# The last unit of a retention layer, written out, with the output projection's first step begun inside it

**Trace summary.** One profiled execution on the slowest core, in us unless ns is written; L12 is line 12 of the kernel. 1 busy time (PEld: TensorE's weight loads), 2 busy tenths in 40 slices (PEclk: granted clock), 3 DMA queues, 4 the chain that ended last, 5 costly groups with the idle time before them and its releaser, 6 DMA issues. The chain is left out here.

```text
span 1224.7 us, 22632 instructions
## 1 busy us (share of the span) xinstructions
PE 1151.9 (94%) x8550; PEld 1077.5 (88%) x8550; DVE 765.8 (63%) x1047; ACT 590.6 (48%) x953; POOL 251.8 (21%) x475
## 2 busy tenths in 40 slices
PE   6999999998999999899988998799999989999998
PEld 5999999798999999799976665799997889999997
DVE  4585743538878843686635778557536378788434
ACT  5446642454766644432343334255515556655533
POOL 5001000210764530000000111001002106655400
PEclk9999999998999999899999999799999989999999
DMA  9747563843455455554437999748739434544441
GB/s 243 213 140 275 192 221 138 344 150 103 143 167 171 129 159 165 179 172 158 130 125 252 305 364 351 240 161 303 240 127 372 128 115 151 171 161 130 139 146 60
DMA packets 177594, 233.74 MB, mean 191 GB/s; under 512 B 5406, under 2 KB 153258, under 8 KB 177520
## 3 DMA queue, kind: packets, MB, share of 16 engines
q1 hardware_dynamic: 159504, 170.21, 42.9%
q0 software_dynamic: 17760, 62.42, 14.2%
q10 hardware_dynamic: 256, 0.07, 0.0%
HBM read 207.50 MB, written 25.16 MB: 190 GB/s over the span
## 5 line engine op out<-in xcount | busy, mean ns | idle before, releaser
L377 DVE TENSOR_TENSOR wl<-raw,wh 128x2048 fp32r<-128x2048 f32 (+2 forms) x144 | 308.6, 2143 | 256.4 <-ACT wh L374 256.1
L460 PE MATMUL ps<-hh,wh 128*128 128x288 f32 x1376 | 412.7, 300 | 13.0 <-DVE wl L377 4.1
L460 PE MATMUL ps<-hl,wh 128*128 128x288 f32 x1376 | 408.1, 297 | 0.0
L460 PE MATMUL ps<-hh,wl 128*128 128x288 f32 x1376 | 406.9, 296 | 0.0
L374 ACT ACTIVATE wh<-raw 128x2048 fp32r<-128x2048 f32 (+3 forms) x144 | 258.6, 1796 | 271.1 <-PE ps L460 249.2
L460 PEld LDWEIGHTS ps<-hh,wh 128*128 128x128 f32 x1376 | 260.2, 189 | 16.1 <-issue 10.6
L460 PEld LDWEIGHTS ps<-hh,wl 128*128 128x128 f32 x1376 | 261.2, 190 | 0.0
L460 PEld LDWEIGHTS ps<-hl,wh 128*128 128x128 f32 x1376 | 260.6, 189 | 0.2
L460 PE MATMUL ps<-aH,wh 128*128 128x288 f32 x352 | 104.5, 297 | 0.0
L460 PE MATMUL ps<-aL,wh 128*128 128x288 f32 x352 | 103.8, 295 | 0.0
L460 PE MATMUL ps<-aH,wl 128*128 128x288 f32 x352 | 103.6, 294 | 0.0
(11 more groups left out here) (325 smaller groups left out, 1925.1 us busy)
## 6 DMA issues: line engine op xcount, KB each, us to landing
raw<-w_ffn_up SPq DMA_DIRECT2D x44, 1024.0 KB, 5.1
ring<-cache_mem_k POOLq DMA_DIRECT2D x16, 1024.0 KB, 7.2
raw<-w_in_odd SPq DMA_DIRECT2D x16, 1024.0 KB, 5.3
raw<-state_retention SPq DMA_DIRECT2D x16, 1024.0 KB, 7.2
out<-raw POOLq DMA_DIRECT2D x16, 1024.0 KB, 6.4
raw<-w_ffn_down SPq DMA_DIRECT2D x16, 768.0 KB, 4.9
raw<-w_in_even SPq DMA_DIRECT2D x10, 1024.0 KB, 7.6
raw<-w_ffn_down SPq DMA_DIRECT2D x16, 640.0 KB, 4.3
```

The costliest lines, as they stand in the source:

```text
L377: e.tensor_tensor(wl[:, c % 2, 0:kn, :], src, wh[:, c % 2, 0:kn, :].bitcast(F32), ALU.subtract).then_inc(lo_ready, 1)
L460: mm = pe.matmul(out, lhsT, rhs, start=(kc == 0 and n_k == 0 and n == 0), stop=(kc == g.nk - 1 and n_k == kn - 1 and n == 2))
```

**Timings so far.**

| | us |
|---|---|
| median of 3 runs | 1225.99 (1224.89 to 1230.02) |
| profiled execution, its time | 1226.41 |
| its span | 1224.7 |
| PE (matmul) busy | 1151.9 (94%) |
| DVE (VectorE) busy | 765.8 (63%) |
| ACT (ScalarE) busy | 590.6 (48%) |

**Computes.**

```python
def retention_block(q, k, v, s_prev, log_g):
    ...
    scores = jnp.einsum('bihd,bjhd->bhij', q, k) * dmat[None]
    o = jnp.einsum('bhij,bjhe->bihe', scores, v)
    o = o + jnp.einsum('bihd,bhde->bihe', q, s_prev) * q_decay[None, :, :, None]
    s_new = jnp.exp(log_g * L)[None, :, None, None] * s_prev + jnp.einsum('bjhd,bjhe->bhde', k * k_decay[None, :, :, None], v)
    return o, s_new

def odd_mixer(o, h, s_prev, pos):
    ...
    z = h @ w_in_odd[o]                       # 1024 -> q 1024, k 1024, v 2048, g 2048
    r, s_new = retention(q, k, v, s_prev.astype(f32), log_g)
    mu = jnp.mean(r, axis=-1, keepdims=True)
    var = jnp.mean(jnp.square(r - mu), axis=-1, keepdims=True)
    r = ((r - mu) * lax.rsqrt(var + EPS)).reshape(B, T, nv).astype(h.dtype)
    out = (jax.nn.silu(g) * r) @ w_out_odd[o]  # 2048 -> 1024
```

**Change tried.** Units 0 to 6 stay in the loop and unit 7 is written out on PE, ScalarE and VectorE. In it the sample rows are normed, turned (into bank 5) and gated before the prompt rows of the unit, and before its second to eighth state update; the conversions of earlier gated rows to high and low parts are spread among these steps. PE begins the first output-projection chunk when heads 0 and 1 are complete (`rg_lo` at 5 of 10), and puts the last four outer products between its matmuls. The first step takes its four chunks in the order (half 0, rows 0 to 1023), (half 1, rows 0 to 1023), (half 0, rows 1024 to 2047), (half 1, rows 1024 to 2047) in place of one half after the other; the loads and the splits follow that order. The prompt rows of unit 7 are turned in the middle of the second chunk.

```diff
-                    src = w[r0 * P:(r0 + kn) * P, bass.ds(cols[idx // g.nk], CW)] \
+                    half = idx // g.nk
+                    if g is G["out", 1] and (i, idx) == (0, 2):
+                        half, r0 = 0, 8
+                    src = w[r0 * P:(r0 + kn) * P, bass.ds(cols[half], CW)] \
                         .rearrange("(t p) n -> p t n", p=P)
...
             g = G["in", 1] if m < 8 else G["out", 1]
-            col = g.cols(GATE_STEP + m // 2, m % 2) if m < 8 else g.cols(0, 0)
-            r0 = 0 if m < 8 else (m - 8) * 8
-            return g.w[r0 * P:(r0 + 8) * P, col:col + CW].rearrange("(t p) n -> p t n", p=P)
+            col = g.cols(GATE_STEP + m // 2, m % 2) if m < 8 else g.cols(0, m - 8)
...
+        def finished(g, i, idx):
+
+            if g is G["out", 1] and isinstance(i, int) and i == 0:
+                return {2: 0, 3: 1}.get(idx)
+            return idx // g.nk if idx % g.nk == g.nk - 1 else None
+
         def tiles_ready(e, g, i, half, j):
 
-            c = g.first + half * g.nk + g.nk - 1
+            c = g.first + max(idx for idx in range(g.per) if finished(g, i, idx) == half)
...
                 for idx in range(g.per):
-                    if idx % g.nk == g.nk - 1:
-                        evac(i, idx // g.nk)
-                    if not (last and idx >= g.per - hold) and not done:
+                    if finished(g, i, idx) is not None:
+                        evac(i, finished(g, i, idx))
+                    if not (last and idx >= g.per - hold) and not done and idx >= skip:
...
-            run(act, g, True, evac, 0, 1)
+            run(act, g, True, evac, 0, 1, skip=g is G["out", 1])
...
-            for n, (h, c) in enumerate(UNITS):
-                if n == 7:
-                    for k in range(6):
-                        high(k)
+            def silus(h):
+                for e in range(4 * h, 4 * h + 4):
+                    act.wait_ge(s("z_ready"), CREDIT + 32 + e + 1)
+                    act.activation(gS[:, e, :], gS[:, e, :], ACT.Silu).then_inc(s("silu"), 1)
+                act.activation(small[:, 7:8], eps_col, ACT.Sqrt)
+
+            def rows_root(n):
+                act.wait_ge(s("ro_mv"), n + 1)
+                act.activation(small[:, 12:13], small[:, 11:12], ACT.Sqrt, bias=eps_col).then_inc(s("ro_root"), 1)
+
+            def sample_high(dh, h):
+                act.wait_ge(s("rg_ready"), 7)
+                act.activation(sample_gates(dh), sample_rows(h), ACT.Copy).then_inc(s("rg_hi"), 1)
+
+            for n, (h, c) in enumerate(UNITS[:7]):
                 if c == 0:
                     act.wait_ge(s("S_ps"), 2 * n + 2)
                     if h:
                         act.wait_ge(s("S2_ready"), 2 * h)
                     act.activation(S1[:], ps[:, 2:4, :], ACT.Copy).then_inc(s("S1_ready"), 1)
                 else:
-                    for e in range(4 * h, 4 * h + 4):
-                        act.wait_ge(s("z_ready"), CREDIT + 32 + e + 1)
-                        act.activation(gS[:, e, :], gS[:, e, :], ACT.Silu).then_inc(s("silu"), 1)
-                    act.activation(small[:, 7:8], eps_col, ACT.Sqrt)
-                if n < DEC_B - 1:
-                    own_keys(n + 1)
-                act.wait_ge(s("ro_mv"), n + 1)
-                act.activation(small[:, 12:13], small[:, 11:12], ACT.Sqrt, bias=eps_col).then_inc(s("ro_root"), 1)
+                    silus(h)
+                own_keys(n + 1)
+                rows_root(n)
                 split_gate(act, n + 2, True)
 
-            act.wait_ge(s("ro_mv"), 9)
-            act.activation(small[:, 12:13], small[:, 11:12], ACT.Sqrt, bias=eps_col).then_inc(s("ro_root"), 1)
+            silus(3)
+            high(0)
+            high(1)
+            rows_root(7)
+            high(2)
+            high(3)
+            sample_high(hh, 0)
+            high(4)
+            split_gate(act, 9, True)
+            high(5)
+            rows_root(8)
             high(6)
+            split(act, G["out", l], 0, 2, True)
+            sample_high(h2h, 2)
             high(7)
...
+            gates(7)
+            split_gate(dve, 8, False)
+            scores(7)
+            update(7, 0)
+            update(7, 1)
+            dve.wait_ge(s("ro_ps"), 8)
+            moments(dve, 7, ps[:, BN, :])
+            low(0)
+            low(1)
+            scaled_rows(dve, 7, ps[:, BN, :])
+            second_state(7)
+            dve.wait_ge(s("rT_ps"), 8)
+            dve.wait_ge(s("silu"), 16)
+            dve.tensor_tensor(rg[:].rearrange("p e (h i) -> p e h i", h=RH), sample_gates(gS),
+                              ps[:, 5, :].rearrange("p (e h i) -> p e h i", e=4, h=RH), ALU.mult).then_inc(s("rg_ready"), 1)
+            low(2)
+            low(3)
+            sample_low(hh, hl, 0, 5)
+            update(7, 2)
+            update(7, 3)
+            low(4)
+            update(7, 4)
+            update(7, 5)
+            split_gate(dve, 9, False)
+            update(7, 6)
+            update(7, 7)
+            dve.wait_ge(s("ro_ps"), 9)
+            moments(dve, 8, ps[:, 6, :])
+            gated(6)
+            scaled_rows(dve, 8, ps[:, 6, :])
+            low(5)
+            low(6)
+            split(dve, G["out", l], 0, 2, False)
             gated(7)
-            scaled_rows(dve, 8, ps[:, BN, :])
-            low(6)
+            sample_low(h2h, h2l, 2, 9)
             low(7)
-            dve.wait_ge(s("rT_ps"), 9)
-            dve.wait_ge(s("rg_lo"), 8)
-            dve.tensor_tensor(rg[:].rearrange("p e (h i) -> p e h i", h=RH), sample_gates(gS),
-                              ps[:, 7, :].rearrange("p (e h i) -> p e h i", e=4, h=RH), ALU.mult).then_inc(s("rg_ready"), 1)
-            for n, (dh, dl) in enumerate(((hh, hl), (h2h, h2l))):
-                dve.wait_ge(s("rg_hi"), 9 + n)
-                dve.tensor_tensor(sample_gates(dl), sample_rows(2 * n), sample_gates(dh).bitcast(F32),
-                                  ALU.subtract).then_inc(s("rg_lo"), 1)
-            split_gate(dve, 9, False)
...
                     for h in range(RH):
-                        pe.matmul(ps[h * NS:(h + 1) * NS, BN, :], QM[:, 2 * h + dt, b * NS:(b + 1) * NS], state(b, h)[:, dt, :],
+                        mm = pe.matmul(ps[h * NS:(h + 1) * NS, BN, :], QM[:, 2 * h + dt, b * NS:(b + 1) * NS], state(b, h)[:, dt, :],
                                   start=False, stop=b == DEC_B - 1 and dt == 1, skip_group_check=True,
                                   tile_position=(0, h * NS))
+                if b == DEC_B - 1:
+                    mm.then_inc(s("ro_ps"), 1)
...
+            unit_scores(7)
+            sample_rows_out(7)
+            sample_outer(7, (0, 1))
+            unit_state(7)
+            pe.wait_ge(s("rs_ready"), 8)
+            turn_rows(7, 5)
+            sample_outer(7, (2, 3))
+            unit_rows(7)
+
+            def last_unit(k):
+                if k == 0:
+                    pe.wait_ge(s("z_ready"), CREDIT + 48)
+                    pe.wait_ge(s("rg_lo"), 5)
+                elif k in (2, 4, 5, 7):
+                    sample_outer(7, ({2: 4, 4: 5, 5: 6, 7: 7}[k],))
+                elif k >= 8:
+                    pe.wait_ge(s("rg_lo"), 10)
+
+            go = G["out", l]
+            rows = lambda k: (hh[:, k, :], hl[:, k, :]) if k < 8 else (h2h[:, k - 8, :], h2l[:, k - 8, :])
+            for idx, (half, kc) in enumerate(((0, 0), (1, 0), (0, 1), (1, 1))):
+                c = go.first + idx
+                pe.wait_ge(lo_ready, c + 1 + CREDIT)
+                for j in range(2):
+                    for n in range(8):
+                        k = 8 * kc + n
+                        if j == half == 0:
+                            last_unit(k)
+                        xh, xl = rows(k)
+                        w_h, w_l = (w[:, c % 2, n, j * P:(j + 1) * P] for w in (wh, wl))
+                        out = ps[:, 2 * half + j, 0:T]
+                        pe.matmul(out, w_h, xh, start=k == 0, stop=False)
+                        pe.matmul(out, w_h, xl, start=False, stop=False)
+                        mm = pe.matmul(out, w_l, xh, start=False, stop=k == 2 * DT - 1)
+                    mm.then_inc(w_used, 1)
+                    if (idx, j) == (0, 1):
+                        pe.wait_ge(s("SR_new"), 64)
+                    if (idx, j) == (1, 0):
+                        pe.wait_ge(s("rg_ready"), 8)
+                        turn_rows(8, 7)
...
-                else:
-                    products(pe, G["out", l], mixed, sq_ready, first_sq, i0=0, i1=1,
-                             need=lambda k: pe.wait_ge(s("rg_lo"), 9 + k // 8))
```

More of the change, by code:

```diff
@@ L309, in gate_weights @@
             g = G["in", 1] if m < 8 else G["out", 1]
-            col = g.cols(GATE_STEP + m // 2, m % 2) if m < 8 else g.cols(0, 0)
-            r0 = 0 if m < 8 else (m - 8) * 8
-            return g.w[r0 * P:(r0 + 8) * P, col:col + CW].rearrange("(t p) n -> p t n", p=P)
```

(127 more changed lines are left out.)

**Effect.** The edit saved 0.81% of the run time.

The changed kernel took 1216.40 us (median; 1214.51 to 1217.75) against 1225.99 us (1224.89 to 1230.02): ratio 0.9919, 95% interval 0.9907 to 0.9932, so 9.6 us less. The profiled execution took 1215.76 us, its span is 1214.1 us against 1224.7 us, with the same 22632 instructions and the same busy time of VectorE.

What follows compares the result with a forecast made beforehand. PE bounds the whole span, but VectorE's chain bounds unit 7. The step's end moves from 801.6 to 793 us, 8.6 us, less 1 us: 1226.0 - 7.5 = 1218.5 us, 8 times in 10 between 1213 and 1226 us.

Steps and rivals of the forecast that it cites:

- The start of the projection near 765.5 us, 9.3 us earlier: Unit 7 to projection: first chunk no longer waits for about 9 us of VectorE's work, so it starts near 765.5 us.
- First 96 products, outer products and turning done near 779 us: Projection's first step on PE: 96 products at 0.125 us take 12 us, four outer products and turning about 1.5 us.
- VectorE done near 781 us, so that PE waits 2 us: During the first step: VectorE finishes postponed work and two 2.3 us weight splits near 781 us; PE waits some 2 us.
- The end of the step: 793 us, against 801.6 us before: Projection's first step: the other 96 products end at 793 us, against 801.6 us before, 8.6 us gained.
- 1 us taken off for hand-overs and for a clock that may fall again: Deduction of 1 us from the 8.6 us gain; the clock before was 0.50 behind the pause.
- The way to a slower time: half the clock for the whole first step: First step: 192 products at 0.227 us end at 809.1 us, giving 1233.5 us; chance of slower 0.08.
- The stages behind keep the gain: Stages behind the projection wait for its own progress and should keep the gain: 1226.0 - 7.5 = 1218.5 us.

**Why the prediction was right.**

The main cause: half of the projection's first step, 96 of its 192 products, now runs on PE while VectorE finishes unit 7. Before, the first product started at 774.77 us, as VectorE's last low part came to its end (774.96 us); now the last low part ends later, at 779.68 us, and 96 products are done by then. From unit 7's first matmul to the end of the step the stretch shrank from 49.10 to 39.04 us. The parts add up: 96 products at 0.133 us are 12.8 us that run beside VectorE; a clock that no longer falls ahead of the step gives back 2.67 us; against that, the last gated rows are ready 5.08 us later in the stretch (25.82 against 20.74 us), mainly since two weight splits more, 2.3 us each, now stand ahead of them. That makes 10.4 us, against 10.06 us measured. With the same rewritten unit but no product before the last gated rows the kernel took 1228.48 us, against 1225.95 us for the kernel before and 1216.40 us for the changed one. The contraction halves are what supplies the products: with the first step taken half by half again, and all else of the change kept, the kernel took 1226.74 us, because PE had 48 products, then stood 5.23 us for the last rows and went on at a clock of 0.50. That run overstates the order's share: some 2.3 us of the pause were the third chunk's weight split, which that order did not need so early, and 1.67 us a clock that fell within unit 7. By this estimate some 6 of the 10 us hang on the order of the chunks.

The forecast was 7.5 us less (1218.5 us, between 1213 and 1226); measured were 9.6 us less (1216.4 us). The mechanism was right, an early start and a first half of the step that fills VectorE's time; the sizes were less so. Point by point:

- **The start of the projection near 765.5 us, 9.3 us earlier.** Measured 764.76 us, 10.0 us earlier. Counting which of VectorE's work the first chunk no longer waits for was the right way to it.
- **First 96 products, outer products and turning done near 779 us.** The last of these products starts at 779.16 us. But the term was built of a wrong size: 0.125 us for a product, read as 40 instructions in a window of 5 us. A window counts every instruction that touches it, also those over its edges. The changed kernel's timeline has one product every 0.133 us (785.10, 785.23, 785.37), so 96 take 12.8 us, not 12, and 192 take 25.6 us, not 24.
- **VectorE done near 781 us, so that PE waits 2 us.** VectorE was done at 779.68 us; PE's next product came 0.67 us after the last one in place of 0.133 us, so some 0.5 us were lost. Overestimated by 1.5 us.
- **The end of the step: 793 us, against 801.6 us before.** Measured 792.90 and 803.32 us, a gain of 10.4 us. In the new kernel the short product and the long wait cancelled, about 1.1 us each, so that 793 us came out is in part luck. In the kernel before nothing cancelled them: the short product is 1.1 us over the remaining products, and the count of 59 products by 785 us, the sum of two windows, is 57 in the timeline. So its end was put 1.7 us too early and the gain came out that much too small.
- **1 us taken off for hand-overs and for a clock that may fall again** (8.6 less 1 is 7.6; 7.5 was taken). It was not lost: the granted clock is 1.00 in every window from 750 to 810 us of the changed kernel. The clock belonged to the gain: with filler matmuls that kept it up in the kernel before, the first step took 25.88 us in place of 28.55 us, 2.67 us less. The changed kernel has these 2.67 us free, but the four outer products, the turning and the short wait now lie within the step, which therefore takes 28.14 us, nearly what it took before.
- **The way to a slower time: half the clock for the whole first step.** It did not occur. Where PE did pause for 5 us (with the projection held back until all rows were ready, and with the step taken half by half) the clock was at 0.50 in the window of 5 us behind the pause, but at 0.95 and 0.99 in the next. The 0.227 us of a product at half clock came from a window too; the timeline has 0.240 us.
- **The stages behind keep the gain.** They do: the first cache loads come 10.43 us earlier, the end of the span 10.6 us.

The two clock levels can be seen in the spacing of the products. In PE's timeline of the kernel before, around the moment when the clock rises:

```profile
780.18 0.44 PE L460 MATMUL ps<-hl,wh 128*128 128x288 f32 x1
780.42 0.44 PE L460 MATMUL ps<-hh,wl 128*128 128x288 f32 x1
780.66 0.36 PE L460 MATMUL ps<-hh,wh 128*128 128x288 f32 x1
780.86 0.29 PE L460 MATMUL ps<-hl,wh 128*128 128x288 f32 x1
780.99 0.29 PE L460 MATMUL ps<-hh,wl 128*128 128x288 f32 x1
```

It is 0.240 us at 1.2 GHz (granted clock 0.50) and 0.133 us at 2.4 GHz (1.00), with PE at work without a pause from 774.77 us until the clock rose. The Trainium skill ("TensorE: Matmul & The Clock Gate", Back-to-back issue gap) gives, for a matmul by itself, columns / 1.2 GHz for the first, 240 ns at 288 columns, and the trace agrees; for the second it gives columns / 2.4 GHz + 2.5 ns, 122.5 ns, and the trace, where each product also has its weight load, differs with 133 ns, which decides here.

Not settled is the size of the outer products' share: with them ahead of the projection the stretch is 1.04 us longer, the median 2.8 us higher, and the interval (0.9908 to 0.9981 of before) holds both. Not tried was the order of the two norms by itself, the prompt rows of unit 7 first and the sample rows second, with the overlap kept; nor the step half by half with the third chunk's split behind the last rows.

**What to carry to other kernels.**

Where a stage that one engine bounds is followed by one that another bounds, look for the part of the second that needs only the first results, and order its loops so that enough of that part is there: here two chunks of early products brought 9.6 us, while the one run with a single early chunk, which kept a weight split of 2.3 us where it was in the way, took as long as the kernel before (1226.74 us). A contraction split in halves, with the accumulators of both column halves open at once, lets a matmul begin when half of its input is ready. The Trainium skill says it in general ("Perfetto Trace Analysis", Optimization Strategy: "performance may be improved by interleaving those regimes"), and the runs agree: the same instructions took 1228.48 us without the interleaving and 1216.40 us with it. Take the time of one instruction from the distance of two starts, not from a count in a short window.

**What was not expected of the hardware.**

The granted clock did not follow from the instructions alone. Up to the projection's start PE has the same work in the changed kernel and in the one with the first step taken half by half. In windows of 3 us, the first of them 2 us after unit 7's first matmul (columns: busy us and instructions of PE, PEld, DVE, ACT, POOL; then PEclk, DMA share, GB/s), the changed kernel shows

```profile
755.86:758.86 3.00, 2.46 (x13) 0.97 (x6) 2.97 (x8) 1.41 (x4) 0.00 (x0) 1.00 0.95 286
758.86:761.86 3.00, 1.37 (x7) 0.60 (x5) 2.96 (x7) 1.33 (x3) 0.00 (x0) 1.00 0.81 264
761.86:764.86 3.00, 2.90 (x9) 1.37 (x8) 3.00 (x7) 2.03 (x3) 0.00 (x0) 1.00 1.04 351
```

and the other kernel, 1.09 us earlier:

```profile
754.77:757.77 3.00, 2.46 (x13) 0.97 (x6) 2.97 (x8) 1.46 (x4) 0.00 (x0) 1.00 0.99 296
757.77:760.77 3.00, 1.37 (x7) 0.60 (x5) 2.96 (x7) 1.33 (x3) 0.00 (x0) 1.00 1.04 362
760.77:763.77 3.00, 2.91 (x5) 1.47 (x5) 3.00 (x7) 2.04 (x3) 0.00 (x0) 0.58 1.10 357
```

PE's busy time is the same in the first two windows, 2.46 and 1.37 us, and in the third the clock is 1.00 in one and 0.58 in the other. The fall cost 1.67 us to the projection's start (12.57 against 10.90 us); PE's busy time there is longer by as much (10.30 against 8.62 us). So after the pause in unit 7, 1.63 us of waiting in both, the clock may fall or not; how often it does in the changed kernel was not measured. The Trainium skill ("TensorE: Matmul & The Clock Gate", What's actually happening) calls the number of matmuls at the low level, from a kernel's start, variable from run to run for the same kernel. These two traces are of two kernels and of a fall in their midst, so they fit it and do not show it. That the clock varies with the same kernel is on record: over 26 runs of the kernel before, its mean over the span went from 0.982 to 0.989.
